# A causal pooling mixer: band products on TensorE, or doubling additions on GpSimd over channel-major float32

## The chip, the cores and the metric

The kernel runs on the 8 cores of one Trainium2 chip. Each core computes one of the 8 batch entries, 4096 tokens of 1024 channels, and the cores exchange nothing. The metric is the device time of the slowest core in microseconds (us); lower is better. In the profile PE is TensorE, DVE is VectorE, ACT is ScalarE, POOL is GpSimd, and SP is SyncE, which issues DMAs here. PEld is PE's weight load.

## The reference

One decoder layer: a half-step SwiGLU, a mixer, a second half-step SwiGLU, each behind an RMS norm, and a final norm. The mixer projects the normed tokens to 2560 channels. The first 512 of them, `u`, are pooled, and the other 2048 are q, k, v and g of a 4-head chunked retention. Pooling is what the change touches:

```python
def pool_mixer(u, pool_w, pool_scale):
    # 4 groups of 128 channels, windows 2, 4, 8, 16
    for gi, w in enumerate(POOL_WINDOWS):
        xg = ug[:, :, gi, :]
        window_sum = ...                      # sum of the last w tokens
        count = jnp.minimum(t, float(w))
        pooled = window_sum / count - xg      # trailing mean minus the token
        outs.append(pooled @ pool_w[gi])      # 128 x 128
    return jnp.concatenate(outs, axis=-1) * pool_scale
```

## The kernel before

**Tiles and stages.** A core works through 8 tiles of 512 tokens, four chunks of 128 each. Per tile there are six stages on PE: `a1` (gate and up of the first FFN, 22 steps `f`), `b1` (down), `in` (the mixer's projections), `wo` (output projection), `a2` and `b2` (second FFN). The stages of neighbouring tiles are interleaved: the main loop for tile `i` runs in(i), a1(i+1), wo(i), b1(i+1), a2(i), b2(i). Tile 0's a1 and b1 stand ahead of it. For the last tile the mixer's pieces lie between steps of a2 of tile 6.

**Mixer pieces.** Everything of the mixer that is not a projection is cut into pieces r = 0 to 12. Each engine's program runs piece r after step f = r of the gate/up stage: PE does `gate_up` (16 matmuls, L335) and then its piece; ACT does `silu` (L744) and its piece; DVE does `act` (L1010) and its piece. In the main loop, f = r. Pooling on PE is `pool_bands`: for each group, each 128-token chunk of `u` is multiplied by a 128 x 128 band matrix (L502), and the previous chunk by a second one (L506). ACT then moves the result to `pooled` (L820), and `pool_map` (L515) multiplies it by `pool_w`. `pooled` shares the memory of `xmT`, the normed input of the projections.

**Weights.** A stream of 512 KB bf16 blocks goes through a ring of 11 buffers (`NS = 11`), in the order in which PE reads them: 22 for a1, 11 for b1 (4 steps of the 22-term sum each), 10 for in, 4 for wo, and 22 and 11 again. A block's DMA waits in `free_slot` until PE has read the block 11 places ahead. In its first uses a block comes from float32 `wf` through a converting DMA, called a cast here, which only GpSimd issues: `cast_upto`, L1260. At use number `1 + k % 4` (k is the block's number, tiles count from 0) it is also stored to `scr` in bf16, and from then on SP loads it from there (L1356). So the a1 blocks for tile 1 are all casts, of those for tile 2 three in four, for tile 3 two in four, for tile 4 one in four, and none after that. Step f = 7 is the last of the four residues: it is still a cast in all four of them.

**GpSimd's order.** For each tile its program issues the casts that are due, does the rotation of q (`rope_q`, L1276 to L1282), a few casts between, then at the `in` stage's sixth block `cast_upto(place[("in", i, 6)] + NS)`, which covers a1 steps up to f = 6. Then come the four `gate` products (L1290), and then `cast_upto` of the next tile's stretch, which issues f = 7 and everything behind it. A wait in this program holds up every cast behind it.

**SP's order.** Loads and stores of weights in stream order, with a store of block n - 4 (a wait on that block's cast) ahead of block n's load; x, y and the rotation table between them.

Of the kernel before, what the change touches and what calls it, by code (L numbers as in the profile page):

```python
# [15 lines left out]
NTT = 4  # L16
# [11 lines left out]
def build_nc(ntiles=S // T):  # L28
# [14 lines left out]
    c_bands = din("c_bands", [128, 12, 128])  # L43
    c_mask = din("c_mask", [128, 128])
    c_fac = din("c_fac", [128, 8])
    c_gc = din("c_gc", [128, 512])
# [4 lines left out]
    with es:  # L51
# [18 lines left out]
        rope_t = [sb(f"rope{i}", [128, NTT, 128], F32) for i in range(2)]  # L70
        ident = sb("ident", [128, 128], BF)
        bands = sb("bands", [128, 12, 128], BF)
        mask_t = sb("mask_t", [128, 128], F32)
        fac_t = sb("fac_t", [128, 8], F32)
        gc_t = sb("gc_t", [128, 512], F32)
# [5 lines left out]
        up_tok = sb("up_tok", [128, 5, 512], BF)  # L81
# [28 lines left out]
        rope_sem = [sem("rp0"), sem("rp1")]  # L110
# [41 lines left out]
        s_p1 = sem("s_p1")  # L152
        s_p1e = sem("s_p1e")
# [129 lines left out]

        def free_slot(e, n):
# [13 lines left out]
        def tensor_program(e):  # L298
# [62 lines left out]

            def qk_transpose(ti, c):
                n = ti * 4 + c
                pbf = psum[2][:].bitcast(BF)
                if c == 0:
                    e.wait_ge(s_silu, a_before_proj(ti))
                else:
                    e.wait_ge(s_qkT, n)
                for qi, (t, slot, s) in enumerate(((qrot, c % 2, s_rq), (krot, c, s_rk))):
                    e.wait_ge(s, n + 1)  # L370
                    for hh in range(H):
                        r = e.transpose(out=pbf[:, qi * 512 + hh * 128: qi * 512 + (hh + 1) * 128],  # L372
                                        in_=t[:, slot, hh * 128:(hh + 1) * 128], identity=ident[:])
                r.then_inc(s_qk, 1)
# [15 lines left out]
            def projections(ti, nxt):  # L390
# [86 lines left out]
            def b_transpose(ti, c):  # L477
                n = ti * 4 + c
                pbf = psum[7][:].bitcast(BF)
                e.wait_ge(s_btok, 4 * (n + 1))  # L480
                if c == 0:
                    e.wait_ge(s_p1e, ti * 4 + 4)
                elif c == 1:
                    e.wait_ge(s_dT, n)
                else:
                    e.wait_ge(s_p2e, ti * 4 + c - 1)
                for hh in range(H):
                    r = e.transpose(out=pbf[:, hh * 128:(hh + 1) * 128],
                                    in_=btok[:, c % 2, hh * 128:(hh + 1) * 128], identity=ident[:])
                r.then_inc(s_d, 1)  # L490

            def pool_bands(ti, g):
                if g == 0:
                    e.wait_ge(s_ev, ti * 16 + 16)
                    if ti == 0:
                        e.wait_ge(pw_sem, 32)
                else:
                    e.wait_ge(s_p1e, ti * 4 + g)
                for c in range(NTT):
                    n = ti * 4 + c  # L500
                    bcur = bands[:, g * 3 + (2 if n == 0 else 0), :]
                    r = e.matmul(out=psum[7][:, c * 128:(c + 1) * 128],  # L502
                                 lhsT=up_tok[:, n % 5, g * 128:(g + 1) * 128],
                                 rhs=bcur, start=True, stop=(n == 0))
                    if n > 0:
                        r = e.matmul(out=psum[7][:, c * 128:(c + 1) * 128],  # L506
                                     lhsT=up_tok[:, (n - 1) % 5, g * 128:(g + 1) * 128],
                                     rhs=bands[:, g * 3 + 1, :], start=False, stop=True)
                r.then_inc(s_p1, 1)

            def pool_map(ti, g):
                e.wait_ge(s_dT, ti * 4 + (2, 3, 4, 4)[g])
                if g == 3:
                    e.wait_ge(s_p2e, ti * 4 + 3)
                e.matmul(out=psum[7][:], lhsT=poolw_t[:, g, :], rhs=pooled[:, g, :],  # L515
                         start=True, stop=True).then_inc(s_p2, 1)

            def retention_piece(ti, r):
                if r == 0:
                    scores(ti, 0)  # L520
                    pool_bands(ti, 0)
                if r == 1:
# [154 lines left out]
        def scalar_program(e):  # L677
# [92 lines left out]
            def take_u(ti, c):  # L770
                e.wait_ge(s_proj, ti * 20 + 17 + c)
                if ti > 0:
                    e.wait_ge(s_p1, ti * 4)
                e.activation(out=up_tok[:, (ti * 4 + c) % 5, :], in_=psum[4 + c][:], func=AF.Copy).then_inc(s_ev, 1)
# [76 lines left out]
            def retention_piece(ti, r):  # L851
                if r < 4:
                    take_bands(ti, r)
# [40 lines left out]
            e.wait_ge(c_sem, 80)  # L894
# [66 lines left out]
        def vector_program(e):  # L961
# [67 lines left out]
            def rope_k(ti, c):  # L1029
# [5 lines left out]
                cos4, sin3 = cos_sin(rope_t[ti % 2], c)  # L1035
                if c == 0:
                    e.wait_ge(rope_sem[ti % 2], 16 * (ti // 2 + 1))
# [13 lines left out]
            def state(ti, c):  # L1051
# [8 lines left out]
                e.tensor_tensor(out=R32[:], in0=R32[:], in1=gc_t[:], op=ALU.mult).then_inc(s_st, 1)  # L1060
# [37 lines left out]

            def gate_outputs(ti, c):
# [17 lines left out]
            def retention_piece(ti, r):  # L1117
                if r == 0:
                    mask_scores(ti, 0)
                if r == 2:  # L1120
                    mask_scores(ti, 1)
                    gate_outputs(ti, 0)
                if r == 4:
# [38 lines left out]
            e.wait_ge(c_sem, 80)  # L1162
# [88 lines left out]
        def gpsimd_program(e):  # L1251
# [10 lines left out]
            def rope_q(ti, c):  # L1262
# [21 lines left out]

            def gate(ti, c):
# [11 lines left out]
            cast_upto(NS)  # L1297
            e.memset(R32[:], 0.0).then_inc(s_rinit, 1)
            e.memset(Rbf[:, 0, :], 0.0).then_inc(s_rinit, 1)
            for i in range(NT):  # L1300
                cast_upto(place[("in", i, 0)] + NS)
                if i == 0:
                    e.dma_start(out=bands[:], in_=c_bands).then_inc(pw_sem, 16)
# [8 lines left out]
                for c in range(NTT):  # L1312
                    gate(i, c)
            cast_upto(len(stream))

        def sync_program(e):
# [18 lines left out]
            def load_rope(ti):  # L1335
                if ti >= 2:
                    e.wait_ge(s_rk, (ti - 1) * 4)
                    e.wait_ge(s_rq, (ti - 1) * 4)
                e.dma_start(out=rope_t[ti % 2][:],
                            in_=c_rope[ti * T:(ti + 1) * T, :].rearrange("(t p) d -> p t d", p=128)  # L1340
                            ).then_inc(rope_sem[ti % 2], 16)
# [73 lines left out]
def make_consts():  # L1415
    ident = np.eye(128, dtype=np.float32)
    windows = (2, 4, 8, 16)
    bands = np.zeros((128, 12, 128), np.float32)
    s = np.arange(128)[:, None]
    t = np.arange(128)[None, :]  # L1420
    for g, w in enumerate(windows):
        cur = ((s <= t) & (s > t - w)).astype(np.float32) / w - (s == t).astype(np.float32)
        prev = ((s - 128 <= t) & (s - 128 > t - w)).astype(np.float32) / w
        cnt = np.minimum(t + 1, w).astype(np.float32)
        first = ((s <= t) & (s > t - w)).astype(np.float32) / cnt - (s == t).astype(np.float32)
        bands[:, g * 3 + 0, :] = cur
        bands[:, g * 3 + 1, :] = prev
        bands[:, g * 3 + 2, :] = first
# [7 lines left out]
    gc = np.repeat(np.exp(log_gamma * C)[None, :, None], 128, axis=0)  # L1436
    gc = np.repeat(gc, 128, axis=2).reshape(128, 512).astype(np.float32)
# [3 lines left out]
    return dict(c_ident=ident, c_bands=bands, c_mask=mask, c_fac=fac, c_gc=gc, c_rope=rope)  # L1441


def weight_blocks(w1a, w3a, w2a, w_in, w_out, w1b, w3b, w2b):
# [8 lines left out]
    def proj_blocks(w):  # L1453
        w = w.reshape(2, 4, 128, 5, 512)[:, :, :, (1, 2, 3, 4, 0), :]
        return w.transpose(3, 0, 2, 1, 4).reshape(10, 128, 2048)
# [33 lines left out]
```

## Time and profile before

| | |
|---|---|
| median of 3 runs | 2393.0 us (2391.72 to 2395.35) |
| the profiled execution: its own time | 2390.22 us |
| its span, on the slowest core (core 7) | 2388.6 us; the other cores 2375.3 to 2387.2 us |
| busy in the span | PE 98%, DVE 33%, ACT 33%, POOL 14% |
| DMA | 440.74 MB in packets, 185 GB/s mean |

Busy time is a union over a pipelined engine, so that 98% says that PE hardly ever waits, not that it is at its peak. The profile's strip in 40 slices shows when each engine and the DMA engines are in use. The rows below are from the slowest core.

### The profile page before, as it was taken

To read this page: it belongs to the slowest core of one execution; us is meant where nothing else is said; L and a number is where in the kernel's file an instruction comes from. 1 tells how busy PE (TensorE), PEld (TensorE's weight loads), DVE (VectorE), ACT (ScalarE), POOL (GpSimd) and SP (SyncE) were. 2 spreads that over 40 slices of the span, in tenths; PEclk is the share of its full clock that TensorE was granted. 3 is DMA by queue.
4 is the path that set the end of the run, shared out by engine and by line. 5 is a ranking of instruction groups with operands and counts; after the bars stand their busy time and mean duration, and the time that the engine had idled before them with its cause. 6 is when DMAs were issued, how large, how long until landed. Compare 5 with 4: busy or idle time off the path is not lost.

```text
span 2388.6 us, 35613 instructions; the slowest of 8 cores (2375.3 to 2388.6 us)
## 1 busy us (share of the span) xinstructions
PE 2329.5 (98%) x11900; PEld 1098.8 (46%) x11900; DVE 795.8 (33%) x1283; ACT 778.3 (33%) x1503; POOL 341.3 (14%) x481
## 2 busy tenths in 40 slices
PE   6989999999998999999999999999999999999998
PEld 2335444444444544444444444444444444444443
DVE  2135232432324423243232533225232252342322
ACT  2116231362222523136222352223512245235221
POOL 2123111331111301122000300003000030030000
PEclk9999999999999999999999999999999999999999
DMA  9969989899799996999689865778446474444472
GB/s 202 170 103 179 190 169 172 177 220 200 158 191 194 239 213 145 215 220 275 181 166 244 213 206 163 191 215 253 150 134 208 150 248 146 133 169 141 123 238 80
DMA packets 160878, 440.74 MB, mean 185 GB/s; under 512 B 52160, under 2 KB 56384, under 8 KB 160704
## 3 DMA queue, kind: packets, MB, share of 16 engines
q0 software_dynamic: 41136, 147.38, 38.0%
q1 hardware_dynamic: 80256, 278.96, 35.9%
q10 hardware_dynamic: 39312, 12.14, 3.0%
q8 instruction: 103, 1.69, 0.3%
q14 instruction: 71, 0.58, 0.1%
HBM read 517.61 MB, written 58.72 MB: 241 GB/s over the span
## 4 chain that ended last, share of the span: by engine, by line
PE 89%; DMA 5%; POOL 2%; issue 1%; DVE 1%; ACT 1%; ACTq 0%; SPq 0%; DVEq 0%; POOLq 0%
PE ps L335 49%; PE ps L346 24%; PE ps L358 8%; PE ps L565 4%; DMA ring<-wf 3%; PE ps L317 1%; DMA h<-x 1%; DMA qkT<-x 1%; POOL qs L1279 1%; POOL qsin L1276 0%; ACTq L731 0%; POOL qsin L1277 0%; POOL qrot L1282 0%; PE ps L470 0%; PE ps L372 0%
## 5 line engine op out<-in xcount | busy, mean ns | idle before, releaser
L335 PE MATMUL ps<-xnT,ring 128*128 128x512 bf16 x5632 | 1242.1, 380 | 1.0 <-DVE xnT L1002 1.0
L335 PEld LDWEIGHTS ps<-xnT,ring 128*128 128x128 bf16 x5632 | 547.5, 98 | 644.0 <-issue 4.9
L346 PE MATMUL ps<-ring,actT 128*128 128x512 bf16 x2816 | 623.9, 383 | 14.4 <-DMA ring<-wf 14.4
L1010 DVE TENSOR_TENSOR actT<-silu,ps 128x512 bf16<-128x512 f32 x352 | 241.4, 686 | 1000.9 <-PE ps L335 883.1
L346 PEld LDWEIGHTS ps<-ring,actT 128*128 128x128 bf16 x2816 | 276.5, 99 | 349.7 <-issue 29.7
L744 ACT ACTIVATE silu<-ps 128x512 f32<-128x512 f32 x352 | 210.5, 598 | 676.3 <-PE ps L335 668.4
L1260 POOL DMA_DIRECT2D ring<-wf x280 | 149.0, 538 | 1285.0 <-PE ps L335 750.2
L358 PE MATMUL ps<-ring,xmT 128*128 128x512 bf16 x1280 | 289.2, 381 | 0.2 <-issue 0.2
L1018 DVE SCALAR_TENSOR_TENSOR h<-ps,h 128x512 f32<-128x512 f32 x128 | 88.0, 690 | 385.5 <-PE ps L346 385.5
L358 PEld LDWEIGHTS ps<-ring,xmT 128*128 128x128 bf16 x1280 | 123.0, 98 | 137.9 <-issue 2.7
L686 ACT ACTIVATE xnb<-h 128x1024 bf16<-128x1024 f32 x72 | 76.1, 1057 | 333.6 <-DVE h L1018 131.2
L565 PE MATMUL ps<-ring,xmT 128*128 128x512 bf16 x512 | 111.8, 379 | 0.0
L969 DVE SCALAR_TENSOR_TENSOR xnb<-h,rstd,gain 128x1024 bf16<-128x1024 f32 x72 | 93.7, 1302 | 8.0 <-DVE rstd L967 0.3
L1276 POOL TENSOR_TENSOR qsin<-qs,rope 128x256 f32<-128x256 f32 x32 | 29.3, 917 | 463.7 <-ACT qs L751 460.6
L713 ACT ACTIVATE junk<-h 128x1024 bf16<-128x1024 f32 x32 | 33.8, 1056 | 153.3 <-issue 58.5
L565 PEld LDWEIGHTS ps<-ring,xmT 128*128 128x128 bf16 x512 | 50.2, 98 | 60.4
L317 PE MATMUL ps<-ident,xnb 128*128 128x128 bf16 x480 | 38.4, 226 | 29.8 <-DVE xnb L969 21.8
L1026 DVE TENSOR_TENSOR h<-ps,h 128x512 f32<-128x512 f32 x64 | 44.1, 689 | 49.7 <-PE ps L565 49.7
L744 ACT ACT_TABLE_LOAD x41 | 52.6, 1283 | 5.6 <-PE ps L335 4.9
L317 PEld LDWEIGHTS ps<-ident,xnb 128*128 128x128 bf16 x480 | 32.7, 101 | 43.9 <-issue 32.2
L829 ACT ACTIVATE junk<-ps,fac_t 128x128 bf16<-128x128 f32 x128 | 45.1, 371 | 12.8 <-PE ps L472 12.8
L1290 POOL TENSOR_TENSOR sgb<-sg,retg_b 128x512 bf16<-128x512 f32 x32 | 42.0, 1314 | 42.0 <-ACT sg L768 40.8
(75 smaller groups left out, 1136.5 us busy)
## 6 DMA issues: line engine op xcount, KB each, us to landing
ring<-scr SPq DMA_DIRECT2D x360, 512.0 KB, 5.7
ring<-wf POOLq DMA_DIRECT2D x280, 512.0 KB, 17.8
scr<-ring SPq DMA_DIRECT2D x80, 512.0 KB, 10.0
h<-x SPq DMA_DIRECT2D x32, 512.0 KB, 18.3
y<-h SPq DMA_DIRECT2D x32, 512.0 KB, 12.6
qkT<-x SPq DMA_DIRECT2D x24, 512.0 KB, 12.8
gain<-gains ACTq DMA_DIRECT2D x4, 512.0 KB, 11.2
rope<-c_rope SPq DMA_DIRECT2D x8, 256.0 KB, 5.9
```

What stands on the lines that cost most here:

```text
L317: r = e.transpose(out=pbf[:, kc * 128:(kc + 1) * 128], in_=xnb[:, tt, kc * 128:(kc + 1) * 128], identity=ident[:])
L335: r = e.matmul(out=psum[2 * (f % 2) + half][:], lhsT=w[:, half, kc, :], rhs=xnT[:, kc, :], start=(kc == 0), stop=(kc == KC - 1))
L346: r = e.matmul(out=psum[4 + tt][:], lhsT=actT[:, f, tt * 128:(tt + 1) * 128], rhs=w[:, m % 4, :], start=(f == 0), stop=(f == NF - 1))
L358: r = e.matmul(out=psum[4 + j % 4][:], lhsT=xmT[:, kc, c * 128:(c + 1) * 128], rhs=w[:, kk, :], start=(kc == 0), stop=(kc == KC - 1))
L565: r = e.matmul(out=psum[4 + tt][:], lhsT=mixT[:, j, tt * 128:(tt + 1) * 128], rhs=w[:, j % 4, :], start=(j == 0), stop=(j == KC - 1))
L686: e.activation(out=xnb[:, tt, :], in_=src, func=AF.Square, accum_out=ssq[:, tt:tt + 1]).then_inc(s_sq, 1)
L744: e.activation(out=silu_t[f % 2][:], in_=psum[2 * (f % 2)][:], func=AF.Silu).then_inc(s_silu, 1)
L829: r = e.activation(out=junk[:, hh * 128:(hh + 1) * 128], in_=psum[5 + p2][:, hh * 128:(hh + 1) * 128], func=AF.Square, scale=fac_t[:, hh:h ...
L969: e.scalar_tensor_tensor(out=xnb[:, tt, :], in0=src, scalar=rstd[:, tt:tt + 1], in1=gain_t[gi][:], op0=ALU.mult, op1=ALU.mult).then_inc(s_ ...
L1010: e.tensor_tensor(out=actT[:, f, :], in0=silu_t[f % 2][:], in1=psum[2 * (f % 2) + 1][:], op=ALU.mult).then_inc(s_act, 1)
L1018: e.scalar_tensor_tensor(out=hbuf[hb][:, tt, dh * 512:(dh + 1) * 512], in0=psum[4 + tt][:], scalar=0.5, in1=hbuf[hb][:, tt, dh * 512:(dh + ...
L1260: e.dma_start(out=ring[m % NS][:], in_=wf[blk_no[m]]).then_inc(cast_sem[m % NS], 16)
```

## The change

Pooling leaves PE. The projection of `u` is made with the operands exchanged (`project_u`: weights stationary, `xmT` moving), so that channels lie on partitions and tokens run along the free axis. It has as many matmuls of the same shape as before, 32 a tile. ACT moves it in float32 to `uT`, which holds 16 tokens of halo and 512 tokens for each group. GpSimd forms the trailing sums by doubling: 1, 2, 3 and 4 additions over 528 columns for windows 2, 4, 8 and 16 (`window_sums`), a correction of 16 columns in tile 0, and a copy of the last 16 tokens to the halo. DVE scales the sum and subtracts the token (`pooled_minus_token`) after its pieces 1, 3, 5 and 7. `pool_bands` and `take_bands` are gone, and with them the band matrices. Where the space comes from: the rotation table is single now, and the decay table `gc_t` has 4 columns and is broadcast. The core of the diff:

```diff
-                    project(ti, 16 + c, 4, c)
+                    project_u(ti, c)

+            def project_u(ti, g):
+                w = need("in", ti, 8 + g // 2)[:].rearrange("p (g k f) -> p g k f", g=2, k=KC)
+                for kc in range(KC):
+                    r = e.matmul(out=psum[4 + g][:], lhsT=w[:, g % 2, kc, :], rhs=xmT[:, kc, :],
+                                 start=(kc == 0), stop=(kc == KC - 1))
+                r.then_inc(s_proj, 1)

-            def pool_bands(ti, g):
-                ...
-                for c in range(NTT):
-                    ...
-                    r = e.matmul(out=psum[7][:, c * 128:(c + 1) * 128],
-                                 lhsT=up_tok[:, n % 5, g * 128:(g + 1) * 128],
-                                 rhs=bcur, start=True, stop=(n == 0))
-                    if n > 0:
-                        r = e.matmul(...)
-                r.then_inc(s_p1, 1)
             def pool_map(ti, g):
                 e.wait_ge(s_dT, ti * 4 + (2, 3, 4, 4)[g])
+                e.wait_ge(s_pl, ti * 4 + g + 1)

 # ScalarE
-                e.activation(out=up_tok[:, (ti * 4 + c) % 5, :], in_=psum[4 + c][:], func=AF.Copy).then_inc(s_ev, 1)
+                    e.wait_ge(s_halo, ti * 4 + g + 1)
+                    e.wait_ge(s_pl, (ti - 1) * 4 + g + 1)
+                e.activation(out=uT[:, g, 16:528], in_=psum[4 + g][:], func=AF.Copy).then_inc(s_ev, 1)
-            def take_bands(ti, g):
-                e.wait_ge(s_p1, ti * 4 + g + 1)
-                e.activation(out=pooled[:, g, :], in_=psum[7][:], func=AF.Copy).then_inc(s_p1e, 1)

 # VectorE, after its pieces r = 1, 3, 5, 7 for g = 0, 1, 2, 3
+            def pooled_minus_token(ti, g):
+                if g == 0:
+                    e.wait_ge(s_proj, ti * 20 + 20)
+                e.wait_ge(s_add, add_count(ti, g))
+                e.scalar_tensor_tensor(out=pooled[:, g, :], in0=wsum[g % 2][:, 16:528], scalar=0.5 ** (g + 1),
+                                       in1=uT[:, g, 16:528], op0=ALU.mult, op1=ALU.subtract).then_inc(s_pl, 1)

 # GpSimd
+            def window_sums(ti, g):
+                base = add_count(ti, g) - g - 1 - (ti == 0)
+                e.wait_ge(s_ev, ti * 16 + 13 + g)
+                e.wait_ge(s_halo, ti * 4 + g + 1)
+                if ti > 0 or g > 0:
+                    e.wait_ge(s_pl, ti * 4 + g)
+                src = uT[:, g, :]
+                for k in range(g + 1):
+                    w = 1 << k
+                    if k > 0:
+                        e.wait_ge(s_add, base + k)
+                    e.tensor_tensor(out=wsum[k % 2][:, 2 * w - 1:528], in0=src[:, 2 * w - 1:528],
+                                    in1=src[:, w - 1:528 - w], op=ALU.add).then_inc(s_add, 1)
+                    src = wsum[k % 2]
+                ...
+                e.wait_ge(s_add, add_count(ti, g))
+                e.tensor_copy(out=uT[:, g, 0:16], in_=uT[:, g, 512:528]).then_inc(s_halo, 1)
                 for c in range(NTT):
                     gate(i, c)
+                for g in range(4):
+                    window_sums(i, g)
             cast_upto(len(stream))
```

The last lines are the end of GpSimd's loop over the tiles, so the next `cast_upto` in its program comes behind the four `window_sums`. A load of the rotation table now waits until the previous tile's rotations are done.

## Rows read from the trace of the kernel before

**Rows 1.** The page: the chain that ended last, shares of the span by engine.
```profile
PE 89%; DMA 5%; POOL 2%; issue 1%; DVE 1%; ACT 1%; ACTq 0%; SPq 0%; DVEq 0%; POOLq 0%
```
**Rows 2.** The page: DMA queues (packets, MB, share of 16 engines); q0 holds the casts.
```profile
q0 software_dynamic: 41136, 147.38, 38.0%
q1 hardware_dynamic: 80256, 278.96, 35.9%
```
**Rows 3.** Chain of waits in order (start, us, what): steps f = 0, 1, 9, 10, tile 2's a1.
```profile
499.12 3.45 PE ps L335 x16
503.24 3.45 PE ps L335 x16
...
536.22 3.45 PE ps L335 x16
539.89 3.45 PE ps L335 x16
```
**Rows 4.** Timeline of POOL (start, us), tile 0: last gate and the casts behind it.
```profile
202.12 1.27 POOL L1290 TENSOR_TENSOR sgb<-sg,retg_b 128x512 bf16<-128x512 f32 x1 [0.83 <-ACT sg L768]
203.33 1.12 POOL L1260 DMA_DIRECT2D ring<-wf  x2
```
**Rows 5.** Timeline of DVE: act of f = 5 for tiles 1 and 2.
```profile
232.36 0.68 DVE L1010 TENSOR_TENSOR actT<-silu,ps 128x512 bf16<-128x512 f32 x1
...
524.73 0.68 DVE L1010 TENSOR_TENSOR actT<-silu,ps 128x512 bf16<-128x512 f32 x1
```
**Rows 6.** Timeline of POOL: a product with both inputs in SBUF, quick and slow.
```profile
169.85 1.27 POOL L1279 TENSOR_TENSOR qs<-qs,rope 128x512 f32<-128x512 f32 x1
...
186.94 1.53 POOL L1279 TENSOR_TENSOR qs<-qs,rope 128x512 f32<-128x512 f32 x1
```
**Rows 7.** Timeline of DVE: a product with both inputs in SBUF, without and beside POOL.
```profile
194.52 0.69 DVE L1060 TENSOR_TENSOR R<-R,gc_t 128x512 f32<-128x512 f32 x1
...
198.65 0.97 DVE L1060 TENSOR_TENSOR R<-R,gc_t 128x512 f32<-128x512 f32 x1
```
**Rows 8.** DMA issues, us to landing: casts issued at 161.9:162.3, 324.1:324.4, 1133:1134.
```profile
ring<-wf POOLq DMA_DIRECT2D x1, 512.0 KB, 7.2
...
ring<-wf POOLq DMA_DIRECT2D x1, 512.0 KB, 7.9
...
ring<-wf POOLq DMA_DIRECT2D x1, 512.0 KB, 5.6
```
**Rows 9.** Chain of waits in order: step f = 7 for tiles 1 and 2.
```profile
235.93 3.45 PE ps L335 x16
...
528.23 3.45 PE ps L335 x16
```
**Rows 10.** DMA issues: casts issued at 203.2:203.6, 286:287, 494.8:495.5, 883:884.
```profile
ring<-wf POOLq DMA_DIRECT2D x1, 512.0 KB, 14.8
...
ring<-wf POOLq DMA_DIRECT2D x1, 512.0 KB, 17.9
...
ring<-wf POOLq DMA_DIRECT2D x1, 512.0 KB, 22.5
...
ring<-wf POOLq DMA_DIRECT2D x1, 512.0 KB, 8.3
```
**Rows 11.** Chain of waits in order: start of b1 for tile 1; block 5 for tile 2.
```profile
303.30 4.75 PE ps L346 x22
...
579.07 22.71 DMA ring<-wf
```
**Rows 12.** Stretches: us, PE, PEld, DVE, ACT, POOL busy, PEclk, DMA share, GB/s.
```profile
212.00:238.00 26.00, 25.87 (x169) 13.44 (x167) 7.38 (x18) 19.12 (x45) 3.17 (x6) 1.00 1.04 190
...
604.00:619.00 15.00, 15.00 (x89) 7.58 (x88) 2.65 (x5) 1.22 (x2) 0.24 (x1) 1.00 0.36 100
```
**Rows 13.** Chain of waits in order: b2 of tile 0 behind a late cast.
```profile
698.69 28.26 DMA ring<-wf
...
727.23 7.71 PE ps L346 x24
```

More of the change, by code:

```diff
@@ L69, in build_nc @@
         pscale_t = sb("pscale_t", [128, 4], F32)
-        rope_t = [sb(f"rope{i}", [128, NTT, 128], F32) for i in range(2)]
+        rope_t = sb("rope_t", [128, NTT, 128], F32)
         ident = sb("ident", [128, 128], BF)
-        bands = sb("bands", [128, 12, 128], BF)
+        corr_t = sb("corr_t", [128, 4, 16], F32)
         mask_t = sb("mask_t", [128, 128], F32)
         fac_t = sb("fac_t", [128, 8], F32)
-        gc_t = sb("gc_t", [128, 512], F32)
+        gc_t = sb("gc_t", [128, H], F32)
         eps_t = sb("eps_t", [128, 1], F32)
@@ L80, in build_nc @@
         rstd = sb("rstd", [128, 8], F32)
-        up_tok = sb("up_tok", [128, 5, 512], BF)
+        uT = sb("uT", [128, 4, 528], F32)
+        wsum = [sb(f"wsum{i}", [128, 528], F32) for i in range(2)]
         v_tok = sb("v_tok", [128, 4, 512], BF)
@@ L151, in build_nc @@
         s_dT = sem("s_dT")
-        s_p1 = sem("s_p1")
-        s_p1e = sem("s_p1e")
+        s_add = sem("s_add")
+        s_halo = sem("s_halo")
+        s_pl = sem("s_pl")
         s_p2 = sem("s_p2")
@@ L282, in slot_read, with add_count @@
             return s_wo, ti * 8 + 4 * (k // 2) + 4
+        def add_count(ti, g):
+            return 10 * ti + (g + 1) * (g + 2) // 2 + (g + 1 if ti == 0 else 4)
         def free_slot(e, n):
@@ L490, in b_transpose @@
                 r.then_inc(s_d, 1)
-            def pool_bands(ti, g):
[L493 to L498, printed above, removed]
-                for c in range(NTT):
-                    n = ti * 4 + c
-                    bcur = bands[:, g * 3 + (2 if n == 0 else 0), :]
-                    r = e.matmul(out=psum[7][:, c * 128:(c + 1) * 128],
-                                 lhsT=up_tok[:, n % 5, g * 128:(g + 1) * 128],
-                                 rhs=bcur, start=True, stop=(n == 0))
-                    if n > 0:
-                        r = e.matmul(out=psum[7][:, c * 128:(c + 1) * 128],
-                                     lhsT=up_tok[:, (n - 1) % 5, g * 128:(g + 1) * 128],
-                                     rhs=bands[:, g * 3 + 1, :], start=False, stop=True)
-                r.then_inc(s_p1, 1)
             def pool_map(ti, g):
                 e.wait_ge(s_dT, ti * 4 + (2, 3, 4, 4)[g])
+                e.wait_ge(s_pl, ti * 4 + g + 1)
+                if ti == 0 and g == 0:
+                    e.wait_ge(pw_sem, 16)
                 if g == 3:
@@ L893, in scalar_program @@
                     e.dma_start(out=retg_b[:], in_=retg.partition_broadcast(128)).then_inc(c_sem, 16)
-            e.wait_ge(c_sem, 80)
+                    e.dma_start(out=corr_t[:], in_=c_corr.rearrange("p (g t) -> p g t", g=4)).then_inc(c_sem, 16)
+            e.wait_ge(c_sem, 96)
             norm_mix(0, 0)
@@ L1059, in state @@
                 e.wait_ge(s_st, 2 * n + 1)
-                e.tensor_tensor(out=R32[:], in0=R32[:], in1=gc_t[:], op=ALU.mult).then_inc(s_st, 1)
+                R3 = R32[:].rearrange("p (h c) -> p h c", h=H)
+                e.tensor_tensor(out=R3, in0=R3, in1=gc_t[:].unsqueeze(2).broadcast_to([128, H, 128]),
+                                op=ALU.mult).then_inc(s_st, 1)
                 e.wait_ge(s_st, 2 * n + 2)
@@ L1119, in retention_piece @@
                     mask_scores(ti, 0)
+                if r == 1:
+                    pooled_minus_token(ti, 0)
                 if r == 2:
@@ L1122, in retention_piece @@
                     gate_outputs(ti, 0)
+                if r == 3:
+                    pooled_minus_token(ti, 1)
+                if r == 5:
+                    pooled_minus_token(ti, 2)
+                if r == 7:
+                    pooled_minus_token(ti, 3)
                 if r == 4:
@@ L1161, in vector_program @@
                 act(0, 0, f)
-            e.wait_ge(c_sem, 80)
+            e.wait_ge(c_sem, 96)
             for hh in range(H):
@@ L1335, in load_rope @@
             def load_rope(ti):
[L1336 to L1339, printed above, removed]
+                if ti >= 1:
+                    e.wait_ge(s_rk, ti * 4)
+                    e.wait_ge(s_rq, ti * 4)
+                e.dma_start(out=rope_t[:],
                             in_=c_rope[ti * T:(ti + 1) * T, :].rearrange("(t p) d -> p t d", p=128)
-                            ).then_inc(rope_sem[ti % 2], 16)
+                            ).then_inc(rope_sem, 16)
             for tt in range(NTT):
@@ L1416, in make_consts @@
     ident = np.eye(128, dtype=np.float32)
-    windows = (2, 4, 8, 16)
-    bands = np.zeros((128, 12, 128), np.float32)
     s = np.arange(128)[:, None]
     t = np.arange(128)[None, :]
[L1421 to L1428, printed above, removed]
+    corr = np.stack([w / np.minimum(np.arange(16) + 1, w) for w in (2, 4, 8, 16)]).astype(np.float32)
+    corr = np.ascontiguousarray(np.broadcast_to(corr.reshape(1, 64), (128, 64)))
     mask = (t >= s).astype(np.float32)
@@ L1440, in make_consts @@
     rope = np.concatenate([np.cos(ang), np.sin(ang)], axis=1).astype(np.float32)
-    return dict(c_ident=ident, c_bands=bands, c_mask=mask, c_fac=fac, c_gc=gc, c_rope=rope)
+    return dict(c_ident=ident, c_corr=corr, c_mask=mask, c_fac=fac, c_gc=gc, c_rope=rope)
 def weight_blocks(w1a, w3a, w2a, w_in, w_out, w1b, w3b, w2b):
```

41 lines of the change are left out of this document (19 added, 22 removed).

## The prediction

> **What bounds the kernel now.** I read the spans of the cores first (all eight within 0.6%), then the page, then the chain of waits in order of time, and last the timelines of POOL and DVE around the mixer. The chain is 89% PE and 5% DMA [rows 1]: work taken off PE shortens the time one for one, as long as the weights keep up. GpSimd is busy for 14% of the span only, and looks free to take additions. But its program also issues the casts, and those are close to a bound of their own. The cast queue moves 147.38 MB in 38.0% of the span [rows 2]: 147.38 / (0.380 x 2388.6) is 162 GB/s, or 3.2 us for a 512 KB block (0.524 MB) when nothing else runs. By the same sum on q1 a plain load or store takes 1.6 us. PE reads one block in 3.45 us of matmuls [rows 3]. While steps of a1 run for tile 1, DMA is busy throughout (share 1.04) [rows 12], and the casts land 15 to 18 us after issue, for tile 2 22.5 us after [rows 10]: several are always queued. So the trace has two clocks, PE's and the casts', and the change gives PE a little and takes from the casts.
>
> **What PE gains.** Steps f = 0 and 1 of tile 2's a1 start 4.12 us apart: 3.45 us of matmuls and 0.67 of a piece. Of that piece 12 matmuls of 128 columns are small: four scores and eight of the bands, 0.67 / 12 = 0.056 us each [rows 3]. Steps 9 and 10, with one matmul of 512 columns between them, are 3.67 apart [rows 3], which is the same rate. `pool_bands` is 32 such matmuls a tile (28 in tile 0, 252 in all): 32 x 0.055 = 1.75 us a tile, 13.8 us in all. ACT loses `take_bands`, which is off the path. The projection of `u` keeps its 32 matmuls. DVE gains four operations of 0.7 to 1.0 us a tile at 33% busy; I cost them at nothing but where a wait hangs on them.
>
> **What the casts lose: where GpSimd stands.** In tile 0 the last gate product ends at 203.3, and the casts of f = 7 and 8 go out at once [rows 4]. The change puts `window_sums` between these two. Follow its waits. Group g waits for the DVE operation of group g - 1, because there are two sum buffers. DVE does group 2 in its piece 5, behind `act` of f = 5. That act ends at 233.04 [rows 5]. So group 3 can't begin before, however fast the additions are, and no cast is issued until it is done. From there, for tile 0:
> - act of f = 5 ends at 233.04, less 1.75 for the four pieces that are shorter: 231.3;
> - DVE scales and subtracts, both inputs in SBUF: 0.69 or, beside GpSimd, 0.97 [rows 7]; I take 0.8: 232.1;
> - four additions over 513 to 527 columns: the nearest rows are products of 512 columns with both inputs in SBUF, 1.27 to 1.53 us [rows 6]. I take 1.31 and 0.14 for the handover to each next one (in the same timeline a dependent step starts that long after): 5.8. The bounds are 5.4 and 6.7;
> - halo copy and, in tile 0 only, the correction of 16 columns: no row; between 0.1 and 0.5 each, I take 0.4 for both, and 0.4 more in tile 0. The cast of f = 7 goes out at 238.7;
> - its landing. The queue is empty by then, so the first casts of two bursts are the nearest rows, 7.2 and 7.9, and a lone cast late in tile 4's a1, with 5.6, is the low end [rows 8]. I take 7.1: 245.8.
>
> PE is ready for f = 7 at 235.93 - 1.75 = 234.2 [rows 9]. It stands for 11.6 us, and f = 7 starts 9.9 us later than before. For tile 2 the same steps from 524.73 + 0.68 [rows 5] give 537.8 against 528.23 [rows 9], 9.6 later; for tiles 3 and 4 the distance from act to f = 7 is the same 2.8 us, and so 9.5 later each. From tile 5 on nothing in a1 is a cast, and GpSimd is done long before it has to issue again.
>
> The Trainium skill ("DMA: Bandwidth & Descriptors", section "Anatomy of one DMA") fits a GpSimd-issued DMA as about 2.0 us plus its bytes at 436 GB/s. With the 1 MB that a cast reads that would be 4.4 us; each of the four stalls would be 2.7 us shorter and the time 11 us lower. The rows, 7.2 and 7.9 with eight cores loading at once, speak against it.
>
> **The clock.** After such a wait PE is slow. In b2 of tile 0, where blocks come one by one, 24 matmuls behind the last wait take 7.71 us instead of 5.18 [rows 13], as the granted clock there is 0.50 (1.2 GHz) at first and 1.00 (2.4 GHz) later. I add 2.5 us to each stall of 11 us. The bounds are 0 and 3.5, one whole step of 3.45 at the half rate.
>
> **The debt.** For tiles 1 and 2 the late step isn't all. DMA runs full from here to b1, so what it misses while GpSimd computes is not made up in a1. b1 is where it is called in: its first sum reads blocks 0 to 5 in 4.75 us.
> - Tile 1: f = 7 landed at 203.33 + 14.8 = 218.1 [rows 4, 10], now at 245.8: 27.7 later, less one store (1.6) that is done in the gap: 26.1. Block 5 of b1 was issued at 286.6 and landed at 304.5 [rows 10]; it is now at 330.6. It was first read 20 matmuls into b1, at 303.30 + 4.3 = 307.6 [rows 11]. So PE is 23.0 late there, with the slow clock behind it 25.5.
> - Tile 2: f = 7 landed at 495.1 + 22.5 = 517.6 [rows 10], now at 537.8: 20.2 later, less two loads and a store done in the gap (4.8): 15.4. Block 5 landed at 601.8 [rows 11], and PE was waiting for it. PE is 15.4 late, and 16.5 with some of the slow clock.
> - The debt ends there. With all of b1 in the ring DMA has little to do: its share is 0.36 from 604 to 619 [rows 12]. The next casts are issued when PE frees blocks, so they move along with PE.
> - Tiles 3 and 4: only half and a quarter of the blocks are casts, DMA has air, and block 5 was in 12 us early (issued at 883.3, landed 8.3 later [rows 10], read 4 us after b1's start at 900.0). Only the stall counts: 9.5 + 2.5 = 12.0 each.
>
> **Sum.** 25.5 + 16.5 + 12.0 + 12.0, and -1.75 for each of the four other tiles: +59.0. The profiled execution took 2390.2, so 2449; the median of the runs is 2.8 higher, 2452.
>
> **The rivals.**
> 1. *No debt.* The queued loads of SP, which run on while GpSimd computes, leave the casts alone afterwards and DMA catches up within a1. Then each tile costs only its stall: 9.9 + 9.6 + 9.5 + 9.5 + 4 x 2.5 - 7.0 = +41.5, 2434. For it: the strip of tile 2 has many transfers besides the casts. Against it: a share of 1.04 in tile 1.
> 2. *A deeper debt.* Tile 3's casts fall behind too, and b2, where PE already waits for a cast in tile 0 [rows 13], starts from a worse place by the same amount: +12 for tile 3 and up to 10 for b2, 2474. Against it: cast landings of 8 to 11 us in tile 3.
> 3. *Faster: the ring covers it.* Blocks up to f = 6 are issued before the additions, seven steps of PE. Were GpSimd through by 234.2 - 7.1 = 227.1, the cast of f = 7 would land in time and only the gain would be left: 2393.0 - 13.8 = 2379. That needs 11.6 us less than I count. The additions are only 5.8 of it; the wait for act of f = 5 alone ends at 231.3. It could be only if the casts were not held up by waits ahead of them in GpSimd's program, and the timeline of POOL speaks against that: every cast stands behind its predecessor's wait.
> 4. *Slow additions.* At a price twice that of the rows (shifted reads of one tensor), each stall grows by 5.8: +23, 2475.
>
> The Trainium skill ("SBUF — State Buffer", section "SBUF: two separate sides") holds that a GpSimd operation and a DVE operation with two SBUF inputs exclude each other for a whole instruction. The 0.97 against 0.69 on DVE [rows 7] agrees. By that rule some additions take up to 0.3 us more, +1 a tile; it shifts the sum within the range.
>
> **How the numbers follow.** Forecast 0.55 (2440 to 2462), no debt 0.17, deeper debt or slow additions 0.18, the ring covers it 0.06, others 0.04. Bounds of the unknown costs, per tile: additions -0.4 and +0.9, landing -1.5 and +0.8, clock -2.5 and +1.0, DVE and halo 0.3 either way; together about -19 and +12 over four tiles. With the rivals on each side the range is 2424 to 2478. A measurement of this kernel tells 0.2% (5 us) from no change. Faster 0.06, same 0.03, slower 0.91.
>
> **What would show it.** In the timeline of POOL after the change: no cast for about 35 us behind the last gate of tile 0, and the additions of group 3 starting at about 232, 1.3 us each. On PE: one gap of about 11 us ahead of f = 7 in a1 of tiles 1 to 4 put down to DMA, none in tiles 5 to 7, and the clock at 0.50 behind it. In b1 of tile 1 waits of 10 us and more in the first sum; in tile 2 a few us; in tiles 3 and 4 none. Steps f = 0 to 3 start 0.44 us closer. Wrong would be: a1 of tile 1 without a gap, additions of 2.5 us, or a b1 of tile 1 that waits for nothing.

## The result, and the profile after

The changed kernel takes 2442.95 us (median; 2441.86 to 2445.88) against 2392.36 for the kernel before: a ratio of 1.0212, 95% interval 1.0195 to 1.0228, so 50.6 us slower. Forecast were 2452 us and a range of 2424 to 2478. In the profiled executions the span of the slowest core went from 2388.6 to 2440.7, +52.1. It is core 4 after the change and was core 7 before; rows set side by side below are of these two. In some executions, whatever the kernel, the cores of one die run longer at a lower granted clock; times of experiments are medians of the others, beside runs of the kernel before on the same chip. The ratio given with each is that of its comparison, with its 95% interval, and can differ a little from that of the medians.

The page first: busy time, the cast queue and the chain by engine, to be held against [rows 1, 2].

```profile
PE 2327.7 (95%) x11648; PEld 1088.0 (45%) x11648; DVE 820.1 (34%) x1315; ACT 763.6 (31%) x1471; POOL 435.4 (18%) x597
...
q0 software_dynamic: 40992, 146.98, 36.8%
...
PE 85%; DMA 9%; POOL 2%; issue 2%; DVE 1%; ACT 1%; DVEq 0%; SPq 0%; POOLq 0%; ACTq 0%
```

252 matmuls are gone, PE's share fell from 98 to 95%, and DMA's share of the chain rose from 5 to 9%. The bytes moved are nearly the same (440.74 and 440.11 MB). Where the time went is seen in the timeline of GpSimd in tile 0 (start, us, what, and in brackets the idle time before it and its releaser), against [rows 4].

```profile
202.04 1.27 POOL L1318 TENSOR_TENSOR sgb<-sg,retg_b 128x512 bf16<-128x512 f32 x1 [0.83 <-ACT sg L762]
203.27 1.06 POOL L1303 TENSOR_TENSOR wsum<-uT 128x527 f32<-128x527 f32 x1
...
215.69 1.06 POOL L1303 TENSOR_TENSOR wsum<-uT 128x527 f32<-128x527 f32 x1 [10.64 <-DVE xmT L1095]
...
223.96 1.06 POOL L1303 TENSOR_TENSOR wsum<-uT 128x527 f32<-128x527 f32 x1 [5.31 <-DVE xmT L1095]
...
231.57 1.06 POOL L1303 TENSOR_TENSOR wsum<-uT 128x527 f32<-128x527 f32 x1 [3.45 <-DVE xmT L1095]
233.07 3.67 POOL L1303 TENSOR_TENSOR wsum<-wsum 128x525 f32<-128x525 f32 x3 [0.43 <-POOL wsum L1303]
...
237.75 5.90 POOL L1267 DMA_DIRECT2D ring<-wf  x11 [0.31 <-issue]
```

The cast of f = 7 went out at 203.33 before and goes out at 237.75 now, with ten others behind it. Of the 34.4 us between, 19.4 are waits for the vector engine (10.64 + 5.31 + 3.45), which does each group only after its piece of the next gate/up step. Group 3 starts at 231.57, as soon as group 2 is taken. On PE, in the timeline:

```profile
244.65 5.91 PE L342 MATMUL ps<-xnT,ring 128*128 128x512 bf16 x16 [10.75 <-DMA ring<-wf]
...
304.70 7.07 PE L559 MATMUL ps<-ring,xmT 128*128 128x512 bf16 x32 [2.61 <-DMA ring<-wf]
312.72 6.20 PE L559 MATMUL ps<-ring,xmT 128*128 128x512 bf16 x28 [0.96 <-DMA ring<-wf]
...
320.43 1.02 PE L353 MATMUL ps<-ring,actT 128*128 128x512 bf16 x4 [0.64 <-DMA ring<-wf]
323.20 1.02 PE L353 MATMUL ps<-ring,actT 128*128 128x512 bf16 x4 [1.74 <-DMA ring<-wf]
326.46 1.86 PE L353 MATMUL ps<-ring,actT 128*128 128x512 bf16 x4 [2.24 <-DMA ring<-wf]
330.12 1.86 PE L353 MATMUL ps<-ring,actT 128*128 128x512 bf16 x4 [1.80 <-DMA ring<-wf]
334.08 1.01 PE L353 MATMUL ps<-ring,actT 128*128 128x512 bf16 x2 [2.09 <-DMA ring<-wf]
...
565.66 5.83 PE L342 MATMUL ps<-xnT,ring 128*128 128x512 bf16 x16 [10.94 <-DMA ring<-wf]
...
883.62 4.00 PE L342 MATMUL ps<-xnT,ring 128*128 128x512 bf16 x9 [10.90 <-DMA ring<-wf]
...
1183.25 4.00 PE L342 MATMUL ps<-xnT,ring 128*128 128x512 bf16 x9 [10.41 <-DMA ring<-wf]
```

Four gaps of 10.4 to 10.9 us, each ahead of f = 7, in a1 of tiles 1 to 4 and in no other; 10.75 + 10.94 + 10.90 + 10.41 = 43.0. Behind the gap of tile 1 PE waits again, 3.6 us in wo (2.61 + 0.96, L559) and 8.5 us in the first sum of b1 (L353), where it gets four matmuls per block and waits for each. The stretches show both causes (PE, PEld, DVE, ACT, POOL busy, PEclk, DMA share, GB/s), against [rows 12].

```profile
206.00:238.00 32.00, 27.89 (x165) 13.91 (x163) 12.27 (x29) 18.87 (x43) 11.27 (x16) 1.00 0.07 22
245.00:300.00 55.00, 54.68 (x256) 24.58 (x255) 11.36 (x20) 16.70 (x32) 6.90 (x13) 0.96 1.03 194
300.00:335.00 35.00, 22.91 (x94) 9.13 (x93) 11.65 (x17) 7.19 (x14) 3.18 (x6) 0.85 1.03 182
244.00:247.00 3.00, 2.35 (x6) 0.87 (x7) 0.00 (x0) 0.00 (x0) 0.00 (x0) 0.50 1.07 162
...
653.00:660.00 7.00, 7.00 (x47) 3.64 (x45) 0.87 (x2) 1.02 (x1) 0.00 (x0) 1.00 0.07 23
```

While GpSimd waits and adds, DMA is used at 0.07. Then it is full, 1.03, until PE has its blocks. Behind the gap the granted clock is 0.50 (1.2 GHz), and the step of f = 7 takes 5.9 us, where a step without a wait takes 3.6 in the same view. Late in b1 of tile 2 (653 to 660) DMA is nearly idle again (0.07), so no cast is overdue any more.

### The profile page after: what moved, and what is told of

Same layout as the page of the kernel before. It is cut to its first block, busy times and chain, and to the rows that moved or that the text cites. A ratio compares the mean times of both kernels' runs of the same rounds, so it can differ in the third digit from the quotient of the medians.

```text
span 2440.7 us, 35443 instructions; the slowest of 8 cores (2423.3 to 2440.7 us)
## 1 busy us (share of the span) xinstructions
PE 2327.7 (95%) x11648; PEld 1088.0 (45%) x11648; DVE 820.1 (34%) x1315; ACT 763.6 (31%) x1471; POOL 435.4 (18%) x597
## 2 busy tenths in 40 slices
DMA packets 160879, 440.11 MB, mean 180 GB/s; under 512 B 52416, under 2 KB 56640, under 8 KB 160704
## 3 DMA queue, kind: packets, MB, share of 16 engines
q1 hardware_dynamic: 80256, 278.96, 34.5%
## 4 chain that ended last, share of the span: by engine, by line
PE 85%; DMA 9%; POOL 2%; issue 2%; DVE 1%; ACT 1%; DVEq 0%; SPq 0%; POOLq 0%; ACTq 0%
PE ps L342 45%; PE ps L353 25%; DMA ring<-wf 7%; PE ps L365 7%; PE ps L559 3%; PE ps L372 2%; PE ps L324 1%; DMA scr<-ring 1%; DMA h<-x 1%; POOL wsum L1303 1%; PE ps L386 0%; POOL qs L1286 0%; POOL qsin L1284 0%; POOL qsin L1283 0%; PE ps L484 0%
## 5 line engine op out<-in xcount | busy, mean ns | idle before, releaser
L353 PE MATMUL ps<-ring,actT 128*128 128x512 bf16 x2816 | 630.0, 385 | 25.6 <-DMA ring<-wf 23.9
L353 PEld LDWEIGHTS ps<-ring,actT 128*128 128x128 bf16 x2816 | 277.7, 99 | 365.5 <-issue 48.4
L365 PE MATMUL ps<-ring,xmT 128*128 128x512 bf16 x1024 | 231.8, 379 | 0.2 <-issue 0.2
L365 PEld LDWEIGHTS ps<-ring,xmT 128*128 128x128 bf16 x1024 | 97.5, 98 | 107.1 <-issue 0.4
L559 PE MATMUL ps<-ring,xmT 128*128 128x512 bf16 x512 | 112.1, 379 | 3.6 <-DMA ring<-wf 3.6
L1283 POOL TENSOR_TENSOR qsin<-qs,rope_t 128x256 f32<-128x256 f32 x32 | 28.5, 891 | 391.2 <-ACT qs L745 388.3
L559 PEld LDWEIGHTS ps<-ring,xmT 128*128 128x128 bf16 x512 | 49.9, 98 | 64.5 <-issue 4.5
L1303 POOL TENSOR_TENSOR wsum<-uT 128x527 f32<-128x527 f32 x32 | 34.1, 1064 | 160.5 <-DVE xmT L1095 160.5
L372 PE MATMUL ps<-xmT,ring 128*128 128x512 bf16 x256 | 56.9, 379 | 0.0
## 6 DMA issues: line engine op xcount, KB each, us to landing
qkT<-x SPq DMA_DIRECT2D x24, 512.0 KB, 10.9
gain<-gains ACTq DMA_DIRECT2D x4, 512.0 KB, 10.9
```

The costliest lines, as they stand in the source:

```text
L353: r = e.matmul(out=psum[4 + tt][:], lhsT=actT[:, f, tt * 128:(tt + 1) * 128], rhs=w[:, m % 4, :], start=(f == 0), stop=(f == NF - 1))
L365: r = e.matmul(out=psum[4 + j % 4][:], lhsT=xmT[:, kc, c * 128:(c + 1) * 128], rhs=w[:, kk, :], start=(kc == 0), stop=(kc == KC - 1))
L372: r = e.matmul(out=psum[4 + g][:], lhsT=w[:, g % 2, kc, :], rhs=xmT[:, kc, :], start=(kc == 0), stop=(kc == KC - 1))
L559: r = e.matmul(out=psum[4 + tt][:], lhsT=mixT[:, j, tt * 128:(tt + 1) * 128], rhs=w[:, j % 4, :], start=(j == 0), stop=(j == KC - 1))
```

## The experiments

**The same casts between the additions.** Only GpSimd's loop is changed against the kernel after the change.

```diff
+                base = place[("in", i, 0)]
                 for g in range(4):
+                    cast_upto(base + (19, 23, 25, 27)[g])
                     window_sums(i, g)
```

> The changed kernel with the casts of a1 steps 7 to 16 issued ahead of and between the four window_sums (up to f = 8 ahead of group 0, f = 12 ahead of group 1, 14 ahead of group 2, 16 ahead of group 3); additions, projection and vector operations as in the change. Theory (the loss is the casts held behind group 3's wait): no gap ahead of f = 7, no debt at b1, only the gain of the bands left. Step f = 0 to 4 are 1.77 us closer per tile and another 0.35 us of waiting between f = 5 and 6 is gone, 8 x 2.1 = 17: 2376 us. Rival (the additions, the float32 eviction or the exchanged operands cost by themselves): it stays near 2443, at least above 2410.

Measured: 2379 us, ratio to before 0.9926 (0.987 to 0.998). All 10 additions, the float32 eviction and the exchanged projection are still there, and 64 us are gone. The timeline of GpSimd in tile 0 (core 2):

```profile
200.45 1.14 POOL L1267 DMA_DIRECT2D ring<-wf  x2
201.58 1.09 POOL L1303 TENSOR_TENSOR wsum<-uT 128x527 f32<-128x527 f32 x1
...
204.76 1.14 POOL L1267 DMA_DIRECT2D ring<-wf  x2 [1.38 <-PE ps L372]
208.28 0.53 POOL L1267 DMA_DIRECT2D ring<-wf  x1 [2.38 <-PE ps L342]
211.89 0.53 POOL L1267 DMA_DIRECT2D ring<-wf  x1 [3.08 <-PE ps L342]
```

So what the change computes is not what costs. The 3 us to the expected 2376 have a place, in the timeline of PE of the same core:

```profile
824.94 5.28 PE L342 MATMUL ps<-xnT,ring 128*128 128x512 bf16 x12 [9.61 <-DMA ring<-scr]
```

That is a step in a1 of tile 3 whose block SP loads. The expectations below call it f = 8; by the order of the matmuls it is f = 5, as it comes behind piece 4 (`b_transpose`, `scores`) and a1 of that tile starts at 796.0 on this core. The wait is there on all eight cores, 2.7 to 9.6 us; in the kernel before it was 4.1 on one core and at most 0.5 on the others. This kernel was compared again, at the end of the section.

**A hold without any addition.** The kernel before, pooling still on TensorE, with one wait in GpSimd's program behind the gate products.

```diff
                 for c in range(NTT):
                     gate(i, c)
+                if i < last:
+                    e.wait_ge(s_act, a_idx(i + 1, 0) * NF + 7)
```

> The kernel before, pooling on TensorE untouched, with one wait added in GpSimd's program behind the gate products: for act of step f = 6. No additions at all. That act ends at 238.2 in tile 1, where the change issued its cast of f = 7 at 237.8, so the same hold. Theory (the hold alone is the loss): f = 7 about 9.4 us late in a1 of tiles 1 to 4, one step at half rate behind it, debt at b1 of tiles 1 and 2: 28 + 14 + 9 + 12 = +63, 2455 us. Rival (the additions' own work or port contention is the loss): 2392 us, the wait being hidden by the ring.

Measured: 2459 us, ratio 1.0253 (1.0132 to 1.0375). Its timelines of GpSimd in tile 0 and of PE in a1 of tile 1 (core 2) could be those of the change:

```profile
201.48 1.27 POOL L1290 TENSOR_TENSOR sgb<-sg,retg_b 128x512 bf16<-128x512 f32 x1 [0.83 <-ACT sg L768]
238.13 5.88 POOL L1260 DMA_DIRECT2D ring<-wf  x11 [35.38 <-DVE actT L1010]
```

```profile
245.75 4.57 PE L335 MATMUL ps<-xnT,ring 128*128 128x512 bf16 x14 [10.47 <-DMA ring<-wf]
```

The hold alone is enough for the whole loss. By the medians it costs more than the change (+67 against +51), as the gain on PE isn't in it: the change has it in each of eight tiles, 2.1 us (worked out below), and 51 + 8 x 2.1 = 68. The traces show that part (in tiles 5 and 6 287.4 us a tile here, 285.3 in the change); that the two totals agree so well is partly luck, as the ratio of 1.0253 is +60 and its interval is wide.

**A shorter hold: gap or debt.** The same wait, for act of step f = 3 in place of f = 6 (`NF + 4` for `NF + 7`).

> The kernel before with the same wait, for act of step f = 3. In tile 1 that act ends at 224.6, a cast issued at 224.8 lands by 232 and f = 7 is not needed before 235.9: no gap ahead of f = 7 in any tile. Theory with debt (DMA runs full from here to b1, so idle DMA time is called in there): landing of f = 7 moves by 13.8 - 1.6 us, 3.1 us of slack in b1 of tile 1: +9, tile 2 about +2, tiles 3 and 4 nothing: 2403 us, and all of it as waits in b1. Rival (no debt, only the gap ahead of f = 7 counts): 2392 us, same as before.

Measured: 2407 us, ratio 1.0052 (1.0019 to 1.0085). There is no gap ahead of f = 7 in any tile. The timelines of GpSimd and of PE on core 5 show the hold and where the time goes in tile 1:

```profile
222.43 4.84 POOL L1260 DMA_DIRECT2D ring<-wf  x9 [21.78 <-DVE actT L1010]
```

```profile
290.86 15.00 PE L565 MATMUL ps<-ring,xmT 128*128 128x512 bf16 x60 [3.07 <-DMA ring<-wf]
...
309.42 1.02 PE L346 MATMUL ps<-ring,actT 128*128 128x512 bf16 x4 [1.83 <-DMA ring<-wf]
312.50 1.86 PE L346 MATMUL ps<-ring,actT 128*128 128x512 bf16 x4 [2.05 <-DMA ring<-wf]
316.15 1.86 PE L346 MATMUL ps<-ring,actT 128*128 128x512 bf16 x4 [1.78 <-DMA ring<-wf]
320.11 1.01 PE L346 MATMUL ps<-ring,actT 128*128 128x512 bf16 x2 [2.10 <-DMA ring<-wf]
```

3.07 + 1.83 + 2.05 + 1.78 + 2.10 = 10.8 us of waits in wo and b1, 68 to 98 us after the hold ended. PE is slowed there as well: its granted clock is 0.80 from 300 to 335. A late cast costs in two ways: at once, if PE comes first, and later, where PE next takes blocks faster than DMA brings them. This run has only the second. The interval's upper end, 1.0085, is 20 us; the forecast of +11 is inside, no effect is not.

**One addition per group.** Each group makes a single addition, as if every window were 2, and the semaphore counts as before; groups 1 to 3 are computed wrongly.

```diff
-                for k in range(g + 1):
-                    ...
+                e.tensor_tensor(out=wsum[g % 2][:, 1:528], in0=src[:, 1:528],
+                                in1=src[:, 0:527], op=ALU.add).then_inc(s_add, g + 1)
```

> The changed kernel with one addition per group instead of 1, 2, 3 and 4 (so the windows of groups 1 to 3 are computed as if they were 2, and their result is left wrong); all waits stand. Theory (only what lies between the vector operation of group 2 and the next cast counts): group 3's chain is three additions shorter, 3.6 us with handovers, in each of four tiles: 2443 - 14.5 = 2428 us, and with the debt of tiles 1 and 2 falling one for one. The other three removed additions lie in waits and give nothing. Rival (the cost is proportional to the additions' work on GpSimd, 10 a tile before and 4 now): six tenths of 50.6 + 17 go, 2403 us.

Measured: 2426 us, ratio 1.0115 (1.0072 to 1.0158); 17 us below the change, where 14.5 were expected and the rival had 40. (The first line is group 3's only addition.) GpSimd in tile 0 (core 1):

```profile
229.86 1.06 POOL L1299 TENSOR_TENSOR wsum<-uT 128x527 f32<-128x527 f32 x1 [5.85 <-DVE xmT L1095]
...
231.93 0.60 POOL L1267 DMA_DIRECT2D ring<-wf  x1 [0.32 <-issue]
```

With the additions nearly gone the cast still waits for the vector engine's group 2 at 229.8. The waits hold it for the most part; the 17 us are what three additions less behind the last wait are worth, in four tiles and with the debt.

**Held in tile 0 only.** The kernel with the casts between, with them left behind the sums in tile 0.

```diff
-                    cast_upto(base + (19, 23, 25, 27)[g])
+                    if i > 0:
+                        cast_upto(base + (19, 23, 25, 27)[g])
```

> The kernel with the casts between the window_sums, except in tile 0, where they stay behind all four as in the change. Theory (the hold of tile 0 costs its stall and a debt at b1 of tile 1; the step f = 0 of tile 2 came 28.7 us later in the trace of the change, 30.8 with the gain of the pieces taken out): 2378 + 30.8 = 2409 us, with a gap of about 11 us ahead of f = 7 and 8 to 12 us of waits in wo and b1 in that tile alone. Rival (no debt, each of the four tiles costs the same stall of 10.9 and 2.4 for the slow step): 2378 + 13 = 2391 us.

Measured: 2409 us, ratio 1.0073 (1.0052 to 1.0093). One hold of four costs 30 us, where a stall and a slow step are 13. So the four tiles aren't alike, as the debt says. The traces say the same without the medians: from f = 0 of tile 1 to f = 0 of tile 2 six cores take 317.9 to 321.6 us here, and 290.1 with the casts between. In the timeline of PE (core 2):

```profile
241.76 5.73 PE L342 MATMUL ps<-xnT,ring 128*128 128x512 bf16 x16 [11.29 <-DMA ring<-wf]
...
302.50 7.07 PE L559 MATMUL ps<-ring,xmT 128*128 128x512 bf16 x31 [2.31 <-DMA ring<-wf]
...
321.02 1.33 PE L353 MATMUL ps<-ring,actT 128*128 128x512 bf16 x3 [2.17 <-DMA ring<-wf]
```

The gap is 11.3 us, and the waits in wo and b1 behind it come to 11.2, where 8 to 12 were expected.

**The additions on the vector engine.** `window_sums` is moved as it is into DVE's program, directly ahead of the operation that takes its result.

```diff
 # VectorE
             def pooled_minus_token(ti, g):
+                window_sums(ti, g)
 # GpSimd
-                for g in range(4):
-                    window_sums(i, g)
```

> The change with the same additions, correction and halo copy made by the vector engine, directly ahead of the operation that scales and subtracts, in its pieces 1, 3, 5 and 7; GpSimd's program is free of them, so its casts are where they were before. Theory (only the place of the casts matters, not who adds): as with the casts between the sums, 2378 us; the additions are 0.7 us each on DVE and the step behind piece 7 has 4 of them, a copy and the last operation, 4.5 us in a step of 3.9, which the double buffers of gate and up hide. Rival (DVE becomes the bound in piece 7): act of f = 8 up to 2 us late in each of 8 tiles and PE with it, 2394 us. Rival (the additions or the exchanged projection cost by themselves): near 2443.

Measured: 2384 us, ratio 0.9943 (0.9895 to 0.999). Piece 7 on DVE (core 4):

```profile
238.26 0.68 DVE L1000 TENSOR_TENSOR actT<-silu,ps 128x512 bf16<-128x512 f32 x1
238.85 0.70 DVE L1102 TENSOR_TENSOR wsum<-uT 128x527 f32<-128x527 f32 x1
239.66 2.31 DVE L1102 TENSOR_TENSOR wsum<-wsum 128x525 f32<-128x525 f32 x3
...
242.46 0.69 DVE L1117 SCALAR_TENSOR_TENSOR xmT<-wsum,uT 128x512 bf16<-128x512 f32 x1
244.05 0.69 DVE L1000 TENSOR_TENSOR actT<-silu,ps 128x512 bf16<-128x512 f32 x1 [0.90 <-ACT silu L738]
```

DVE is free again at 243.2 and waits for ACT before act of f = 8, so piece 7 isn't a bound. The median lies 6 above the expected 2378, between theory and the first rival (2394); the two best runs are at 2378 and 2379. The traces tell what the rest is not: tiles 5 and 6 take 285.3 us each, as with the casts between, and tile 1 takes 290.5 against 290.1. So the additions on DVE cost under 1 us in all. What is left is the wait ahead of f = 5 in tile 3, for a load by SP, 3.0 to 9.1 us on the eight cores; and the kernel with the casts between has 2383 too, when compared again.

**The wait that is left**, ahead of f = 5 in a1 of tile 3. `if st == "a1" and ti >= 2 and k == 4:`, ahead of the x loads in SP's program, becomes `k == 12`, once on the kernel with the casts between, once on the kernel before. At block 4 the four x loads stand in SP's program directly ahead of the load for f = 5. The condition holds for tile 2 too, so its x loads move as well.

```diff
-                if st == "a1" and ti >= 2 and k == 4:
+                if st == "a1" and ti >= 2 and k == 12:
```

> The kernel with the casts between the window_sums, with one line more: the four loads of x for tile 3 and later are issued by SP at a1 block 12 instead of block 4. In the trace of the kernel with the casts between, one wait is left in a1 of tile 3: 2.7 to 9.6 us ahead of f = 8, for a load by SP that took 40 us to land behind those x loads. Theory (SP's queue is full of x there): the wait goes with its slow step, the slowest cores lose 6 to 12 us: 2368 us. Rival (all of DMA is full there, whatever the order): 2378.

Measured: 2376 us, ratio 0.9936 (0.9918 to 0.9954). No core waits for a DMA in a1 of tile 3 any more, so the cause of that wait is shown. The time fell by 3, not by 10. In the waits of PE on the slowest core (1) (us in total, times, longest) stands what came instead:

```profile
PE ps L353 <- DMA ring<-wf: 14.6, 9, 2.5
...
PE ps L353 <- DMA ring<-scr: 5.7, 1, 5.7
```

The 5.7 are one wait in b1 of tile 2, at 596; the kernel with the casts between had 1.7 us at most there, and 2.8 when compared again.

> The kernel before with only that line: x loads at block 12. In the trace of before the load for f = 8 lands just in time (waits of 0.3 to 0.5 us, one core 4.1). Both theories: no difference that matters, 2391 us; it tells whether the line alone is the gain of the version with both.

Measured: 2388 us, ratio 1.0009 (0.997 to 1.0047): no difference, so the line alone isn't the gain.

**Both once more, in more rounds.**

> The kernel with the casts between the window_sums once more, beside the next one on one chip. Its time of the first look was 2378 to 2383 us. Theory: 2379, ratio to before 0.994.

Measured: 2383 us, ratio 0.9986 (0.9956 to 1.0015).

> The kernel with the casts between and x loads at block 12 once more, beside the one without that line. The wait ahead of f = 8 in a1 of tile 3 is gone in its trace, but the slowest cores still waited 5.5 us in b1 of tile 2 for a load by SP. Theory (the removed wait was on the path of the slowest cores): 3 to 8 us below the one without the line, 2374. Rival (another DMA wait takes its place, the slowest core changes): no difference, 2379.

Measured: 2374 us, ratio 0.9944 (0.992 to 0.9968). That is 9 us below the one without the line, where 3 to 8 were expected and the earlier comparison had shown 3; the two intervals overlap, so the size stays open. With the x loads later (the second of these two) the kernel is faster than before in both comparisons, by 0.6%. Without that line the two comparisons give 0.9926 and 0.9986, and the second interval holds 1: that it beats the kernel before isn't settled. Even so it takes 60 us less than the change as it was made (2443 - 2383).

## Why the prediction was right, and where it was off

- *What GpSimd holds.* Right, in its order and its times. The cast of f = 7 at 237.75 (forecast 238.7), landed 6.7 later (7.1), a gap of 10.75 (11.6), f = 7 at 244.65 (245.8). That the waits for DVE set the start of group 3 is shown by the run with one addition; that the held casts are the whole loss, by the hold without additions.
- *The additions.* Over-priced: 1.06 us each for 521 to 527 columns, against 1.31 from the rows of 512-column products [rows 6]. Only the last of four, over 513 columns, took 1.27. A handover of 0.43 took part of it back. The four of group 3 took 5.2 us from 231.57 on, less than the lower bound of 5.4. Group 3 with its copy, correction and first issue took 6.2 us, not 6.6. By the Trainium skill's rule on two SBUF inputs ("SBUF — State Buffer", "SBUF: two separate sides") some additions would take up to 0.3 us more beside DVE, an estimate from [rows 7]. This trace can't show it: none of the 80 additions ran beside a DVE operation with both inputs in SBUF, and the 32 first ones took 1.056 to 1.069 us each.
- *The slow clock.* 2.5 us assumed for each stall; the start of f = 8 shows 2.0 to 2.3 more, as 5.9 - 3.6 = 2.3 in tile 1, at a granted clock of 0.50 behind each of the four gaps. The b2 that the forecast took the price from [rows 13] is that of tile 1, not of tile 0: before the change b2 of tile 0 starts at 420.7, and b2 of tile 1 at 715.2. The price doesn't hang on that. In this b2 the change comes 0.9 us later still, which is all that came of the second rival.
- *The debt.* Its mechanism stands: the short hold has it alone. Stall and debt together, by the start of step f = 0 of the next tile's a1: tile 1 cost 28.7 us, forecast 25.5; tile 2 13.9, forecast 16.5. Where it would show was forecast too narrowly: 10 us and more of waits in the first sum of b1 of tile 1, and there were 8.5, with 3.6 before them in wo. In tile 1 the forecast left out a link. A cast into a buffer whose block is also stored has to wait for that store, and stores take 10 us while DMA is full. With the ring empty this comes onto the path. That it is the 3 us was not tried. In the chain of waits of the change, between 248 and 304:

```profile
248.18 10.26 DMA scr<-ring
...
293.98 9.87 DMA scr<-ring
```

- *Tiles 3 and 4.* 7.3 and 10.8 us, forecast 12.0 each. This is the term that was most over-sized. In tile 3 the stall and slow step gave 10.6 up to the output projection. Then 3.3 came back: core 7 had waited 2.8 us there before, for a DMA and for the rotation of q, in stretches that a later PE no longer meets. The forecast added to a path that had its own waits without asking which of them the delay would swallow. It is a matter of one core in part. Each core set against itself (1, 3, 5 and 7, which have all records), the four tiles cost 26.7 to 29.8, 10.8 to 15.7, 6.5 to 10.4 and 8.8 to 10.3 us: tile 1 was under-priced and tiles 2 to 4 were over-priced on each of them, and 6.5 is core 7.
- *The gain on PE.* The bands went as forecast, steps f = 0 to 3 are 0.44 closer. But the four last tiles gave back 8.5 us, not 7.0: 2.1 each. The rest is at f = 5 to 6, 4.24 us apart before and 3.90 now. In the old trace PE waits for the masked scores behind f = 5, and ACT's program has a `take_bands` ahead of the `silu` operations that lead to them. That its removal is the cause is read from the order of the operations and wasn't tried; the forecast called `take_bands` off the path and costed its removal at nothing.
- *The rivals.* The total alone doesn't choose between the forecast (2452) and no debt (2434): 2443 lies halfway. No debt is refused by tile 1, which cost 28.7 us where it allowed 9.9 + 2.5, by the short hold and by the run with tile 0 held. Slow additions did not come. The ring covering it (2379) is what the kernel with the casts between shows, once nothing holds them.

In sum: -0.1 at tile 1's start, +28.7, +13.9, +7.3, +10.8 and -8.5 make +52.1, where 59.0 was forecast. That it came so near is luck in part: tile 1 was 3 us too low, and tiles 2 to 4 and the gain 10 us too high.

The Trainium skill's fit of a DMA's time ("DMA: Bandwidth & Descriptors", "Anatomy of one DMA") gave an estimate of 4.4 us to the first landing. The trace has 6.7 to 7.3 us for the first cast after each hold, near the 7.2 and 7.9 of the earlier rows, and the measurement decides.

## What to carry to other kernels

An engine's busy share says what its instructions take, not what its program carries. Before giving a nearly idle engine work that waits for others, list the DMAs that stand behind that place in its program, and how many buffers of lead they have: here 34.5 us of waits and additions, in four tiles, ahead of eleven casts in the first and eight, five and three in the others, cost two per cent, and with the casts issued between the same additions the kernel was no slower than before (0.9926 and 0.9986 of its time). And a late load is paid twice, once where its block is first missed, and once more at the next stage that reads its blocks in a burst, as long as DMA is full between the two.

## What was not expected of the hardware

- A float32 addition on GpSimd of two overlapping, shifted slices of one tile takes 1.06 us for 521 to 527 columns and 1.27 for 513, where products of 512 columns took 1.27 to 1.53 [rows 6]. So the longer additions are faster than the shortest. Why wasn't tried.
- On DVE the same additions take 0.69 to 0.71 us, for 513 columns as for 527. For ten of them that is 7.0 us against 10.8 us on GpSimd.
- A load by SP that stood behind four loads of x took 40 us to land while casts beside it took 11 to 16 us (casts between, core 2, 774 to 806). There the cast queue used 61 to 74% of the DMA engines and SP's 30 to 38%.
